# Squares, row squares, a block's load and the last store moved in a gated RG-LRU and pooling decoder layer

**Trace summary.** One profiled execution on the slowest core, in us unless ns is written; L12 is line 12 of the kernel. 1 busy time (PEld: TensorE's weight loads), 2 busy tenths in 40 slices (PEclk: granted clock), 3 DMA queues, 4 the chain that ended last, 5 costly groups with the idle time before them and its releaser, 6 DMA issues.

```text
span 1098.6 us, 18888 instructions; the slowest of 8 cores (1087.3 to 1098.6 us)
## 1 busy us (share of the span) xinstructions
PE 1027.0 (93%) x4644; PEld 457.5 (42%) x4644; DVE 827.4 (75%) x1178; ACT 760.0 (69%) x1234; POOL 210.1 (19%) x524
## 2 busy tenths in 40 slices
PE   3668899999999999999999999999998999999994
PEld 0223344444444444444444444444443444444442
DVE  4599989888978888987897898888423666766665
ACT  3898887777868777877787767776244566565653
POOL 3322521110111111011011001100002322332221
PEclk9978999999999999999999999999998999999997
DMA  8964995346225524412432221112775788787893
GB/s 157 196 125 85 127 194 148 102 96 155 69 59 134 140 64 109 145 56 59 125 116 60 77 57 52 46 39 58 233 255 139 165 181 227 212 206 193 213 203 109
DMA packets 102458, 142.45 MB, mean 130 GB/s; under 512 B 41408, under 2 KB 63040, under 8 KB 102208
## 3 DMA queue, kind: packets, MB, share of 16 engines
q1 hardware_dynamic: 86192, 120.61, 39.2%
q0 software_dynamic: 14288, 19.01, 13.1%
q10 hardware_dynamic: 1872, 1.63, 0.8%
HBM read 123.51 MB, written 30.95 MB: 141 GB/s over the span
## 4 chain that ended last, share of the span: by engine, by line
PE 71%; DMA 10%; DVE 6%; issue 5%; ACT 4%; SPq 1%; DVEq 0%; ACTq 0%; POOLq 0%; POOL 0%
PE ps L581 53%; PE qs L658 7%; PE qs L671 7%; DMA y<-xr 5%; DMA xin<-x 2%; PE qs L678 2%; DMA mI<-m_scr 1%; DVE bx L875 1%; DMA w_m_sb<-xT 1%; PE ps L610 1%; PE ps L612 1%; DVE hT L864 1%; ACT L742 1%; DMA x<-xT 1%; SPq L353 1%
## 5 line engine op out<-in xcount | busy, mean ns | idle before, releaser
L581 PE MATMUL ps<-hT,w_f_sb 128*128 128x512 bf16 x1536 | 374.6, 389 | 6.3 <-DVE hT L864 3.2
L581 PEld LDWEIGHTS ps<-hT,w_f_sb 128*128 128x128 bf16 x1536 | 153.2, 100 | 200.1 <-issue 28.5
L581 PE MATMUL ps<-hT,w_m_sb 128*128 128x512 bf16 x1024 | 231.9, 379 | 4.9 <-DVE sgb L938 4.9
L875 DVE SCALAR_TENSOR_TENSOR bx<-xs,cst,bx 128x512 f32<-128x512 f32 x192 | 160.6, 836 | 76.4 <-ACT bx L751 62.3
L581 PEld LDWEIGHTS ps<-hT,w_m_sb 128*128 128x128 bf16 x1024 | 100.0, 98 | 126.4 <-issue 6.4
L658 PE MATMUL qs<-w_out_sb,mI 128*128 128x512 bf16 x512 | 118.5, 386 | 6.6 <-DMA mI<-m_scr 6.1
L581 PE MATMUL ps<-x,wp 128*128 128x512 bf16 x512 | 120.9, 379 | 0.0
L671 PE MATMUL qs<-w_pg_sb,x1T 128*128 128x512 bf16 x512 | 120.9, 379 | 0.0
L1034 DVE SCALAR_TENSOR_TENSOR th<-th,qs 128x512 f32<-128x512 f32 x64 | 44.0, 687 | 67.0 <-ACT th L838 67.0
L964 DVE TENSOR_TENSOR_SCAN be<-ba,carry,bx 128x512 f32<-128x512 f32 x64 | 82.2, 1284 | 15.4 <-DVE bx L881 15.0
L748 ACT ACTIVATE xs<-ps 128x512 f32<-128x512 f32 x64 | 38.0, 594 | 61.7 <-PE ps L581 61.5
(11 more groups left out here) (106 smaller groups left out, 1528.7 us busy)
## 6 DMA issues: line engine op xcount, KB each, us to landing
wp<-scr_wp SPq DMA_DIRECT2D x56, 384.0 KB, 3.7
xr<-x SPq DMA_DIRECT2D x32, 512.0 KB, 4.3
y<-xr SPq DMA_DIRECT2D x32, 512.0 KB, 5.2
xT<-xT SPq DMA_DIRECT2D x48, 256.0 KB, 4.0
xin<-x SPq DMA_DIRECT2D x22, 512.0 KB, 5.2
m_scr<-mT SPq DMA_DIRECT2D x64, 128.0 KB, 1.9
mI<-m_scr SPq DMA_DIRECT2D x16, 512.0 KB, 5.5
w_f_sb<-w_in POOLq DMA_DIRECT2D x24, 256.0 KB, 17.5
```

Source lines behind the costliest of these rows:

```text
L581: ins = e.matmul(bank[:], lhsT=w[:, k, :], rhs=src[:, k, :], start=(k == 0), stop=(k == nk - 1))
L875: e.scalar_tensor_tensor(out=y[:], in0=xs[q % 2][:, i:i + T], scalar=col(CW + i * 8 + q % 8), in1=y[:], op0=ALU.mult, op1=ALU.add).then_in ...
```

**Timings so far.**

| | us |
|---|---|
| median of 3 runs | 1096.86 (1093.51 to 1098.76) |
| profiled execution, its own time | 1100.15 |
| its span on the slowest core (core 1) | 1098.6 |
| spans of all cores | 1087.3 to 1098.6 |
| TensorE matmul busy | 1027.0 (93%) |
| VectorE busy | 827.4 (75%) |
| ScalarE busy | 760.0 (69%) |
| GpSimd busy | 210.1 (19%) |

**Computes.**

```python
def reference(x, p, norm_g, w_in, conv_w, conv_b, lru_w_a, lru_b_a, lru_w_x, lru_b_x, ...):
    h = rmsnorm(x, norm_g[i])
    z = h @ w_in[i]                                     # 1024 -> 5120
    xa, ga, xb, gb, ma, mb = jnp.split(z, split_points, axis=-1)
    xa = causal_depthwise_conv(xa, conv_w[i], conv_b[i])   # 4 taps
    ya = rg_lru(xa, ...) * jax.nn.silu(ga)                 # scan along the sequence
    yb = multiscale_pool(xb, pool_w[i], pool_scale[i]) * jax.nn.silu(gb)
    merged = sigmoid(ma) * (ya @ w_proj_lru[i]) + sigmoid(mb) * (yb @ w_proj_pool[i])
    x = x + merged @ w_out[i]
    gate = sigmoid(rmsnorm(x, ple_norm_g[i]) @ w_ple_gate[i])
    x = x + gate * (p[i] @ w_ple_proj[i])
    return rmsnorm(x, final_g)
```

**Modification.** Tile 1's eight squares: chunks 2 to 5 are squared by VectorE (a product of the chunk with itself) in step 2, behind the taps; 0, 1, 6 and 7 stay on ScalarE, 6 and 7 in step 3; the loads are issued one chunk earlier for two steps, and the sums of the squares are ordered anew, as many as before. Row squares: tile 2's stay in steps 5 to 8; those of later tiles move from the last three steps of a tile and the first of the next to every second (even) step, and their loads are issued two steps ahead rather than one. The buffers of the second phase are laid out anew, so that m's second block is loaded in step NQ + GLAG + 2, rows 1 and 2 of x two steps later, and row block 3 and m's third block at the start of the second phase; later blocks of m are asked for in odd units. The last unit is scaled in two halves, and each is stored on its own, the second from ScalarE's queue.

```diff
--- before.py
+++ after.py
@@ -31,7 +31,7 @@
 NCST = 84
 HBA, HBX, HPSC, CH, MH, TMP, EP = 84, 92, 100, 104, 112, 113, 121
 ADDS = (0, 1, 3, 3, 3)
-SUMS = {2: ((0, 1, 0),), 3: ((2, 3, 0), (0, 4, 1)), 4: ((5, 6, 0), (0, 2, 3), (5, 7, 4), (0, 5, 6))}
+SUMS = {2: ((0, 1, 0),), 3: ((2, 3, 2), (4, 5, 4), (0, 2, 6)), 4: ((6, 7, 0), (4, 6, 9), (0, 4, 10))}
 
 
 def norms(q):
@@ -46,8 +46,10 @@
 
 def rows_at(q):
 
-    j, s = (q + 3) // 8 + 1, (q + 3) % 8
-    return 4 * (j - 2) + s if s < 4 and 2 <= j < NT else None
+    if 5 <= q < 9:
+        return q - 5
+    j, s = (q + 6) // 8 + 1, (q + 6) % 8
+    return 4 * (j - 2) + s // 2 if s % 2 == 0 and 3 <= j < NT else None
 
 
 def rms_at(q):
@@ -175,16 +177,16 @@
             w_out = sb2("w_out_sb", [128, 8, D], BF16)
             w_pg = sb2("w_pg_sb", [128, 8, D], BF16)
             w_pe = sb2("w_pe_sb", [128, 2, D], BF16)
-            xr = [sb2("xr%d" % i, [128, D], F32) for i in range(2)]
-            mI = [sb2("mI0", [128, 8, 256], BF16)]
+            xr = [sb2("xr0", [128, D], F32)]
+            mI = [sb2("mI%d" % i, [128, 8, 256], BF16) for i in range(2)]
 
             wst = sb2("wst", [128, D], F32)
             fg = sb2("fg", [128, D], F32)
             stage = [wst, fg]
-            xr += [sb2("xr%d" % i, [128, D], F32) for i in (2, 3)]
-
-            xr += [sb2("xr%d" % i, [128, D], F32) for i in (4, 5)]
-            mI += [sb2("mI%d" % i, [128, 8, 256], BF16) for i in (1, 2)]
+            xr += [sb2("xr%d" % i, [128, D], F32) for i in (1, 2)]
+
+            xr += [sb2("xr%d" % i, [128, D], F32) for i in (3, 4, 5)]
+            mI.append(sb2("mI2", [128, 8, 256], BF16))
             th = [sb2("th%d" % i, [128, 512], F32) for i in range(2)]
             x1b = [sb2("x1b%d" % i, [128, D], BF16) for i in range(3)]
             junk = [sb2("junk%d" % i, [128, D], BF16) for i in range(2)]
@@ -364,7 +366,7 @@
                     n = q - MLAG
                     if q < 5:
                         e.wait_ge(a_xs, q + 1)
-                        for k in {0: (0, 1), 1: (2, 3, 4), 2: (5, 6, 7)}.get(q, ()):
+                        for k in {0: (0, 1, 2), 1: (3, 4, 5), 2: (6, 7)}.get(q, ()):
                             load_x1(k)
                     if 3 <= q < 7:
                         load_rows(q - 3)
@@ -373,7 +375,7 @@
                             load_xT(2, k)
                     if 0 <= n - 1 < NQ:
                         store_m(n - 1)
-                    i = rows_at(q + 1)
+                    i = rows_at(q + 2)
                     if i is not None and i >= 4:
                         load_rows(i)
                     if 0 <= n < 8:
@@ -399,33 +401,35 @@
                         load_pg(q - NQ - GLAG + 1)
                     if q == NQ + GLAG + 2:
                         e.dma_start(out=w_pe[:], in_=scr_wpe).then_inc(d_wout, 16)
-                        load_x(1)
+                        load_m(1)
                     if q == NQ + GLAG + 4:
                         e.wait_ge(v_h, 8 * NT)
+                        load_x(1)
                         load_x(2)
-                        load_x(3)
 
                 for s, n in ((p_ha, NQ), (p_hb, NQ // 2), (p_ca, NQ), (v_m, NQ)):
                     e.wait_ge(s, n)
                 for b in range(2):
                     e.wait_ge(d_m[b], 16 * NQ // 2)
-                load_m(1)
+                load_x(3)
+                load_m(2)
                 e.wait_ge(a_wpg, 8)
                 e.dma_start(out=fg[:], in_=fg_d.partition_broadcast(128)).then_inc(d_st[1], 16)
                 for t in range(NU + 3):
+                    if t % 2 == 1 and t >= 3 and (t + 3) // 2 < 2 * NT:
+                        load_m((t + 3) // 2)
                     if 4 <= t + 2 < NU:
                         load_x(t + 2)
-                        if t % 2 == 0:
-                            load_m((t + 2) // 2)
                     if t < NU:
                         transpose_x1(t)
                     if t >= 3:
                         seq, r0 = rows2(t - 3)
                         a = (t - 3) % 6
                         e.wait_ge(v_y, t - 2)
-                        e.dma_start(out=y_d[seq, r0:r0 + U, :], in_=xr[a][:]).then_inc(d_y[a], 16)
+                        hs = slice(0, 512) if t == NU + 2 else slice(0, D)
+                        e.dma_start(out=y_d[seq, r0:r0 + U, hs], in_=xr[a][:, hs]).then_inc(d_y[a], 16)
                 for a in range(6):
-                    e.wait_ge(d_y[a], 16 * len(range(a, NU, 6)))
+                    e.wait_ge(d_y[a], 16 * (len(range(a, NU, 6)) + (a == (NU - 1) % 6)))
 
             @block.gpsimd
             def _(e):
@@ -598,7 +602,7 @@
                             project("xa", q, w_f[:, XA + s], hT[j % 3], 8)
                     if q == 5:
                         bank, full = claim1(e, "rb", 1)
-                        e.wait_ge(v_s1, 7)
+                        e.wait_ge(v_s1, 11)
                         e.matmul(bank[:], lhsT=ones[:], rhs=sq1[0], start=True, stop=True).then_inc(full, 1)
                     r = q - 1
                     if 0 <= r < NQ:
@@ -811,9 +815,9 @@
                             filled1(e, "ga", NQ - 1)
                         e.wait_ge(d_st[k % 2], 16 * (k // 2 + 1))
                         e.activation(out=w_pg[:, k, :], in_=stage[k % 2][:], func=AF.Copy, scale=col(G2 + k)).then_inc(a_wpg, 1)
-                    for k in {1: (0, 1), 2: (2, 3, 4), 3: (5, 6, 7)}.get(q, ()):
+                    for k in {1: (0, 1), 3: (6, 7)}.get(q, ()):
                         e.wait_ge(d_xc[k], 32)
-                        if k == 4:
+                        if k == 6:
                             e.wait_ge(v_h, 8)
                         e.activation(out=sq1[k], in_=x1[:, k, :], func=AF.Square).then_inc(a_s1, 1)
 
@@ -845,6 +849,10 @@
                             e.wait_ge(a_s3, i)
                         e.activation(out=junk[1][:], in_=xr[i % 6][:], func=AF.Square,
                                      accum_out=stat2[:, 2, i:i + 1]).then_inc(a_s3, 1)
+                seq, r0 = rows2(NU - 1)
+                a = (NU - 1) % 6
+                e.wait_ge(v_y, NU + 1)
+                e.dma_start(out=y_d[seq, r0:r0 + U, 512:D], in_=xr[a][:, 512:D]).then_inc(d_y[a], 16)
 
             @block.vector
             def _(e):
@@ -853,6 +861,7 @@
                     if j == 1:
                         src = x1[:, k, :]
                         e.wait_ge(a_rb, 4)
+                        e.wait_ge(d_xc[k], 32)
                     else:
                         n = norm_no[j, k]
                         src = xT[n % 3]
@@ -948,8 +957,12 @@
                             tap(q, i)
                     for c in now:
                         norm(*c)
+                    if q == 2:
+                        for k in (2, 3, 4, 5):
+                            e.wait_ge(d_xc[k], 32)
+                            e.tensor_tensor(out=sq1[k], in0=x1[:, k, :], in1=x1[:, k, :], op=ALU.mult).then_inc(v_s1, 1)
                     for a, b, n in SUMS.get(q, ()):
-                        e.wait_ge(a_s1, max(a, b) + 1)
+                        e.wait_ge(a_s1, 4 if b > 5 else 2)
                         if n:
                             e.wait_ge(v_s1, n)
                         e.tensor_tensor(out=sq1[a], in0=sq1[a], in1=sq1[b], op=ALU.add).then_inc(v_s1, 1)
@@ -1043,8 +1056,9 @@
                         if i == 0:
                             e.wait_ge(d_st[1], 80)
                         e.wait_ge(p_r3, 2 * i + 2)
-                        e.scalar_tensor_tensor(out=xr[i % 6][:], in0=xr[i % 6][:], scalar=stat2[:, 3, i:i + 1], in1=fg[:],
-                                               op0=ALU.mult, op1=ALU.mult).then_inc(v_y, 1)
+                        for hs in ((slice(0, 512), slice(512, D)) if i == NU - 1 else (slice(0, D),)):
+                            e.scalar_tensor_tensor(out=xr[i % 6][:, hs], in0=xr[i % 6][:, hs], scalar=stat2[:, 3, i:i + 1],
+                                                   in1=fg[:, hs], op0=ALU.mult, op1=ALU.mult).then_inc(v_y, 1)
     return nc
 
 
```

**After the run.** New time over old: 0.9965, so close to no change.

The changed kernel takes 1093.39 us (median of 18 runs, lowest 1091.99), the kernel before, run with it, 1097.62 us (median of 18). The ratio is 0.9965, with a 95% interval of 0.9951 to 0.9979: 0.35% faster, 4.2 us by the medians.

The account below looks back on a forecast made before the run. The prediction took TensorE to bound most of the run, with gains only where it idles: early steps 3 us, seam 3 us, tail 0.8 us. Together 6.8 us of 1096.9 gave 1090 us, range 1084 to 1097.

Parts of the forecast that it names:

- moving row squares between full steps: Most of the run: TensorE is busy 80.00 of 80 us from 700 on, so this gives nothing there.
- 1 us for the first tiles only: Early steps: TensorE idles 1.9 of 40 us from 160 on, of which perhaps 1 us returns.
- the even steps: Early steps: row squares there avoid the steps with the root's table; perhaps 1 us returns.
- Tile 1's squares on VectorE: Steps 2 and 3: four squares fit into VectorE's wait and xs of step 3 comes earlier; 2 us.
- the danger: Step 2: VectorE waits for late loads, 3 us each; with the seam's gain eaten, 1103 us; slower 0.05.
- the landing of the last chunk: Step 2: the load needed by VectorE's last square lands near 46.6 to 47.5, limiting the gain to 2 us.
- The seam: Passage to the second phase: m's second block loaded early wins 3 us of 5.9 lost to wait and lower clock.
- this wait goes over to the first transpose of x1: Seam: that transpose lands at 836.8, TensorE needs it about 835.3; a wait of some 2 us replaces the old.
- the drop of the clock: Seam: the new, shorter wait of some 2 us perhaps brings a new clock drop.
- The tail: Last unit: scaling takes 1.28 us, its store about 7; in halves the store starts 0.6 us earlier; 0.8 us.
- early steps: Steps 2 to 10: 2 us from tile 1's squares and perhaps 1 us from row squares in even steps; 3 us.
- faster by over 0.5%: Whole kernel: the likeliest outcome, chance 0.58, against 0.37 for within 0.5% and 0.05 for slower.

**Why the prediction was only half right.**

**The main cause, which the prediction had excluded.** The row squares' new places and earlier loads make nearly all of the gain, because ScalarE no longer waits for rows that land late. Put alone into the kernel before they give 0.28% (ratio 0.9972, interval 0.9957 to 0.9987) of the 0.35% of the whole change, while each of the other three parts alone gives a ratio of 1.0000 to 1.0004. In the three kernels that compute the layer with the new row squares, the first product with w_out (the start of the second phase) comes at 819.7 to 820.9 us in the mean of the cores, in the four kernels with the old ones at 823.1 to 824.8. The prediction said that moving row squares between full steps gives nothing, since TensorE was busy 80.00 of 80 us, and granted 1 us for the first tiles only. The step that failed is the choice of the window: 700 to 780 holds no row square at all, the last one starts at about 560. This is what happens where they stand (before, core 4: the row's load, ScalarE's square of it, VectorE's product that frees a PSUM bank, and the matmuls that wait for that bank):

```profile
260.54 0.42 SPq L300 DMA_DIRECT2D xin<-x  x1
...
268.46 1.06 ACT L692 ACTIVATE xin<-xin 128x1024 f32<-128x1024 f32 x1 [2.62 <-DMA xin<-x]
...
284.97 0.68 DVE L938 SCALAR_TENSOR_TENSOR sgb<-sgb,ps 128x512 f32<-128x512 f32 x1
285.80 1.89 PE L581 MATMUL ps<-hT,w_m_sb 128*128 128x512 bf16 x8 [1.49 <-DVE sgb L938]
```

The load of a row is issued one step ahead, and behind the store of m in the same queue, at 260.54; the square can start only 7.9 us later. The square stands at the head of ScalarE's step, and ScalarE takes nothing else before it: 2.62 us lost. Then xs (ScalarE's copy of the step's projection), the convolution taps on VectorE and the gates come late; VectorE, busy 11.26 of the 12 us from 279 on, frees the bank with its product sgb late, and TensorE waits 1.49 us one step on. This happens at the end of a tile, where one row square follows another in each step and VectorE also does the norms. In the mean of the six cores whose records are complete, the step from 23 to 24 took 13.4 us before and 11.9 with the change, that from 31 to 32 took 12.9 and 11.9; together 2.5 us, as much as the first product with w_out comes earlier with the row squares alone (823.1 to 820.6). With every second step and a load issued two steps ahead, the same places on the same core of the changed kernel are:

```profile
259.35 0.42 SPq L302 DMA_DIRECT2D xin<-x  x1
...
276.61 1.04 ACT L696 ACTIVATE xin<-xin 128x1024 f32<-128x1024 f32 x1
...
280.70 0.68 DVE L947 SCALAR_TENSOR_TENSOR sgb<-sgb,ps 128x512 f32<-128x512 f32 x1
281.24 3.62 PE L585 MATMUL ps<-hT,w_m_sb 128*128 128x512 bf16 x16
```

The load has 17 us, and nobody waits. The prediction had given another reason for the even steps, that they avoid the root's table. It does not hold: with the same lead and the row squares in the odd steps, where ScalarE also loads that table and goes back (core 4 of that kernel),

```profile
264.76 1.04 ACT L694 ACTIVATE xin<-xin 128x1024 f32<-128x1024 f32 x1
265.71 0.19 ACT L694 ACTIVATION_READ_ACCUMULATOR xin<-xin 128x1 f32 x1
265.91 1.28 ACT L744 ACT_TABLE_LOAD   x1
```

the kernel took 1093.4 us, ratio 0.9966 (0.9946 to 0.9986): the whole gain, beside the two table loads.

That TensorE's wait comes from the late row, and not from one square following another in each step, the traces of the kernels with the old places show: the kernel before, and those where only tile 1's squares, only the second phase's loads or only the tail changed, 32 cores in all. In step 23 ScalarE waited 0 to 3.7 us for its row, and TensorE one step on waited 0.9 us less than that, at most 1.5 us: nothing behind 0 or 0.68, 0.23 behind 1.13, 1.10 behind 1.99, about 1.5 behind every wait of 2.4 us or more. Core 0 of the kernel with only tile 1's squares changed has its squares in the same steps, but its row had landed in time:

```profile
265.13 1.05 ACT L692 ACTIVATE xin<-xin 128x1024 f32<-128x1024 f32 x1
...
281.58 3.62 PE L581 MATMUL ps<-hT,w_m_sb 128*128 128x512 bf16 x16
```

What stays open is how much of the timely landing is due to the lead of two steps and how much to the free step between two squares, as one buffer holds the rows, and its next load can't be issued before the last square is done.

**Tile 1's squares on VectorE: 2 us forecast, none found.** The prediction saw rightly that VectorE idles 6 us in step 3 and that xs of that step would come earlier; in the mean of the cores it comes 2.2 us earlier (47.3 against 49.5). It had even named the danger, a late load in front of an in-order engine, and then put nothing down for it in its sum. The step that failed is the landing of the last chunk: it was taken as 46.6 to 47.5, and on the slowest core of the changed kernel the last of the four squares starts at 50.59. VectorE waits three times, for 1.20, 1.77 and 2.01 us, so that the squares last from 43.54 to 51.5; behind them stands the product that reads thi, an LRU gate in a single buffer, and ScalarE's next write of thi waits 2.06 us for it. So the LRU gates' matmuls that follow start only 0.2 us earlier than before in the mean of the cores, and those of the next step 1.6 us later. With only tile 1's squares changed the ratio was 1.0004 (0.9992 to 1.0016). The cost was moved from one in-order engine to the other. That there was something to win is shown by leaving the four squares and their sums out: the gates' matmuls of that next step start 5.4 us earlier than in the changed kernel, and 3.3 us are left for the rest of the phase. That is a ceiling, as such a kernel leaves out work that the layer needs. My own expectation for that run, that another chain sets the pace and nothing would be left, was wrong.

**The seam: 3 of 5.9 us forecast, at most a little found.** The seam is the passage from the first phase to the second, where TensorE had waited for m's second block. The step that this wait goes over to the first transpose of x1 was right. That the transpose was forecast to land at 836.8, and on the slowest core TensorE waited until 836.84, is luck: it was issued 1.9 us earlier than in the kernel before and took 1.8 us longer to land. Three things were mis-sized. The 5.9 us were those of the slowest core; over the cores TensorE waited 0.8 to 3.4 us for m, and in the mean from the first to the last product with w_out it took 240.7 us before and 240.1 after. The landing was taken as 6.8 us and was 6.8 to 8.6. So the shorter wait of 2 us became 2.2 to 3.7 us on every core, 3.51 us on the slowest, with the drop of the clock that the prediction had called possible: there the granted clock is 0.57 from 835 to 840, a mix of the full 2.4 GHz and the half of it, and 0.75 in the next 5 us. After the wait eight matmuls take 2.3 to 3.6 us on five of the cores, and 1.89, the usual time, on the other three. With only the second phase's loads and buffers changed the ratio was 1.0002 (0.9989 to 1.0015). The cause of the late transpose is its place in the queue: issued at 828.03, behind a row block, m's third block and the final gain (1.5 MB), it took 8.57 us to land (the chain of waits has it whole):

```profile
828.03 8.57 DMA x1T<-x1b
```

With the first two transposes ahead of those loads (in the kernel that also leaves out the four squares, which stand in the first phase) the first one lands in 3.1 to 3.8 us on the 8 cores, the wait is gone on all of them, and the stretch takes 235.5 us, 4.6 us less. The Trainium skill, page "DMA: Bandwidth & Descriptors", section "Queues, rings and completion order", says that on each DMA engine the descriptors of one issuing queue are consumed in ring order; the trace agrees: on core 0 8.57 us behind 1.5 MB, and 3.1 us with none of those loads ahead of it.

**The tail: 0.8 us forecast, none found.** The sum took the 7 us from the last scaling to the end as the store's time (and put down 0.8 us, though it had the store start only 0.6 us earlier). The store lands 2.6 us after its issue, each half 2.0 to 2.2 us; the remaining 4 us and more are behind it, and no halving touches them. Of the 0.5 us won on the transfer a part is lost on the way, as two scalings take 1.41 us where one takes 1.28; where the rest goes the trace does not show. From the start of the last product with w_out to the end it is 27.9 us in both kernels. The Trainium skill, page "DMA: Bandwidth & Descriptors", section "Anatomy of one DMA — SWDGE (gpsimd) path", puts the fixed part of a transfer at about 2 us. The trace agrees in kind, though these stores go by another path: halving the bytes took only about 0.5 of 2.6 us, which leaves some 1.5 us for the fixed part, an estimate from the two sizes.

**The total.** 6.8 us were forecast as 3 (early steps), 3 (seam) and 0.8 (tail); 4.2 us came, of which the row squares alone give 3 by the ratio (0.28% of 1097.6) and 2.2 by the mean of the cores. By the same mean the whole change gives 1.6 us (1089.4 over 17 runs against 1091.0), no more than the row squares alone. The forecast range held because errors of opposite sign met, and because it was 13 us wide and reached up to no change at all; the outcome judged likeliest, faster by over 0.5%, did not come. What the seam adds in the whole change, where it may help the slowest core a little, is under the runs' resolution: it is argued, not shown.

**What to carry to other kernels.**

Look at a busy share in the window that holds the work in question, above all when that work comes once in a tile; a window of 100% elsewhere says nothing about it. A load into a single buffer, issued one step ahead and behind other waits of its queue, can hold up an in-order engine at the head of its step, and the loss shows one or two steps later, on another engine; so ask of every periodic wait by whom it was started. When a wait for one transfer is taken away, look for the next transfer that the same queue owes, and put the one that is needed first ahead of the big ones; that was worth 4.6 us in the mean of the cores here, more than the whole change.

**What the runs showed of the hardware.**

The first transpose by DMA of 256 KB took 3.1 to 3.8 us to land on the 8 cores with none of three loads ahead of it in its queue, and 6.8 to 8.6 us behind their 1.5 MB. Of the 7 us between the last scaling and the end, the whole store took 2.6 us, and halving its bytes did not move the end. Waits of TensorE of nearly the same length at the seam of the changed kernel, 3.51 us on core 0 and 3.49 us on core 6, were followed by different granted clocks: 0.91 and 1.00 in the mean of the 40 us from the first product with w_out on. Of this, the first 16 gate matmuls after the wait took 6.2 us on the one and 3.8 on the other, and the stretch from the first to the last product with w_out 241.9 and 239.2 us, so most of the 2.7 us between them is the clock; what decides it the runs do not tell.
